# S5's sine and cosine tables made beside the MLP, and its pairs begun earlier, in a two-block layer on one core

## The chip, the cores and the metric

One core of a Trainium2 chip runs the whole program in one launch. TensorE (PE in the rows; PEld is its weight load) multiplies, VectorE (DVE), ScalarE (ACT) and GpSimd (POOL) work elementwise, and SyncE (SP) issues transfers. The metric is the device time of one execution in microseconds, as the median of several runs.

## The reference, cut to what matters

256 tokens of width 2048 go through two blocks in float32. The first has mixers, an MLP (2048 to 8192 and back) and a gated embedding; the second has an mLSTM and an S5 layer side by side and a mixture of experts. Only S5 and the place where its tables are made change:

```python
dt = exp(log_dt); mag = exp(lam_re * dt)
ar, ai = mag * cos(lam_im * dt), mag * sin(lam_im * dt)
fr, fi = ...                        # from ar, ai, lam_re, lam_im
xr, xi = u @ (B scaled by fr, fi)   # 64 groups of 16 inputs and 64 states
s[t] = (ar + i*ai) * s[t-1] + x[t]  # complex scan over 256 tokens
y = sr @ c_re - si @ c_im + d * u
```

The kernel turns the complex scan into two real ones: it multiplies x[t] by the conjugate of the angle factor exp(i*angle*t), scans the real and the imaginary part with mag alone, and multiplies the result by exp(i*angle*t) again (the rotation). That needs the sine and cosine of angle*t for every state and token. None of it depends on the tokens' values.

## The kernel before

All large weights come as **units** of 128x1024 floats (512 KB) through one ordered list. For unit n, SyncE loads it into one of 4 slots of `raw`, in order, once the slot's last unit has its low part; ScalarE copies it to a rounded high part `w_hi` (L1862), VectorE subtracts to get the low part `w_lo` (L1033), and TensorE multiplies high and low (L485). `w_hi` and `w_lo` have 3 buffers each. So while TensorE works on unit n, ScalarE and VectorE make unit n+2, and the buffers of n+2 come free when unit n-1 is done.

Every engine has one program in order. Small work is put **beside** the units by generators: after each unit's `ahead(n)` an engine takes one step of each generator up to its next `yield`.

S5 has 4096 states, handled as 16 **pairs** of two 128-row blocks (`PAIRS`). A pair needs:

- ScalarE: angle times token number (L2206, two), two sines (L2216, L2217), and a square and a scaling that turn a half-angle sine into a cosine (L2219, L2221); VectorE, in between, subtracts the whole turns (L1514 and a product, L1427).
- TensorE: the input product into PSUM banks 3 and 4, from the inputs `u2`.
- VectorE: four products of table and PSUM, two sums (L1494 to L1499, and L1427, the helper `product`), and four scans (L1509).
- GpSimd: the rotation, six operations on 128x512 (L2445 to L2452).
- TensorE: the output product (`s5_out`) into bank 5, and for every second pair VectorE adds `d * u` (L1522).

The inputs are the four groups `g_u2` of four units each. Behind them come 64 units (`g_qk2` with `g_v2` or `g_o2`, eight groups of four and four), and the 16 pairs run beside these, one pair in four units. VectorE's convolution of `g_qk2`'s results (L1532, six operations in a row) also falls there. Between the first and the second group of `g_u2` ScalarE and VectorE make the layer's constants (`s5_constants`, with ScalarE at L2190 to L2194); GpSimd then scales C (L2431 to L2440). Then a small unit `n_gates2` and S5's gated output (GLU) follow.

The sines, the angles and GpSimd's buffers are two deep, so the sines of pair p+1 wait for the rotation of pair p-1, and the scans of pair p wait for the rotation of pair p-1.

Of the kernel before, what the change touches and what calls it, by code (L numbers as in the profile page):

```python
# [17 lines left out]
P = 128  # L18
SEQ = 256
# [33 lines left out]
STRIDE = 3  # L53
BUDGET = 26605
# [35 lines left out]
def build(nc, A, out):  # L90
    with ExitStack() as ctx:
# [21 lines left out]
        scratch = nc.dram_tensor("scratch_bias", [NH, 8, 384], F32, kind="Internal").ap()  # L113
        gelu_dram = nc.dram_tensor("scratch_gelu", [NKEY // 2, P, 2 * SEQ], F32, kind="Internal").ap()
# [30 lines left out]
        def two(v):  # L145
# [14 lines left out]
        params_in, small_in, lru_in, rel_stored, bias_in, p_in, params2_in, keys_in = (  # L160
            sem(n) for n in "params_in small_in lru_in rel_stored bias_in p_in params2_in keys_in".split())
        table_made, rel_mm, cmp_bias_mm, rel_copied, cmp_bias_copied, pads_made, minus_abs, lambda_exp, lru_rates = (
            sem(n) for n in "table_made rel_mm cmp_bias_mm rel_copied cmp_bias_copied pads_made minus_abs lambda_exp lru_rates".split())
        lru_conv, lru_mm, lru_sig, lru_decay, lru_arg, lru_root, lru_drive, lru_gelu, lru_y = (
            sem(n) for n in "lru_conv lru_mm lru_sig lru_decay lru_arg lru_root lru_drive lru_gelu lru_y".split())
        small_copied, small_turned, windows_made, gates_made, hid_made, kc_mm, vc_mm, compressed = (
            sem(n) for n in "small_copied small_turned windows_made gates_made hid_made kc_mm vc_mm compressed".split())
# [4 lines left out]
        dt_made, angles_made, trig0_made, coef_made, c_scaled = (  # L172
            sem(n) for n in "dt_made angles_made trig0_made coef_made c_scaled".split())
        s5_angle, s5_turn, s5_trig, s5_bu, s5_bu_taken, s5_scanned, s5_rotated, s5_read_out, s5_y, conv_first, conv_done = (
            sem(n) for n in "s5_angle s5_turn s5_trig s5_bu s5_bu_taken s5_scanned s5_rotated s5_read_out s5_y conv_first conv_done".split())
        gates2_made, glu_in, glu_mm, glu_sig, glu_out, sig_o_made = (
            sem(n) for n in "gates2_made glu_in glu_mm glu_sig glu_out sig_o_made".split())
        log_f_made, forget_exp, decay_mm, decay_taken, diag_made, spread_mm, spread_taken, exponents_made, weights2_made = (
            sem(n) for n in "log_f_made forget_exp decay_mm decay_taken diag_made spread_mm spread_taken exponents_made weights2_made".split())
# [11 lines left out]
        gates_loaded = [sem(f"gates{i}_loaded") for i in range(2)]  # L191
        params2_total = 16 * (1 + 16 + 4 + 16)
# [119 lines left out]
        LRU_STEPS = 14  # L312
        AT_ROUTE = 8
# [75 lines left out]
        o_buf, hid_buf = phase(("mlp_out", KT * SEQ, F32), ("mlp_hidden", CHUNK * 2 * SEQ, F32R))  # L389
# [4 lines left out]
        pt = work[:, 0:512].rearrange("p (k t) -> p k t", k=2)  # L394
# [86 lines left out]
        def tensor_program(t):  # L481
# [106 lines left out]
            t.wait_ge(small_in, 80)  # L588
            t.wait_ge(table_made, 1)
            mm(psum[0:NH, 3, 0:384], tab, hot_rel, True, True).then_inc(rel_mm, 1)  # L590
            for i in range(TT * NCMP):
                made = mm(psum[:, 4, i * NH:(i + 1) * NH], hot_cmp[:, i, :], tab, True, True)
            made.then_inc(cmp_bias_mm, 1)
            def lru(hf):
                yield
                yield
                for i in range(4):
# [3 lines left out]
                    if f == 0:  # L601
                        t.wait_ge(lru_in, 32)
                    if f >= 2:
                        t.wait_ge(lru_sig, f - 1)
                    else:
                        t.wait_ge(cmp_bias_copied, 1)
# [52 lines left out]
            made.then_inc(kc_mm, 1)  # L659
# [5 lines left out]
            made.then_inc(vc_mm, 1)  # L665
# [137 lines left out]
            for i, g in enumerate(g_u2):  # L803
                gemm(g, x2, AT_N2 if i == 0 else None)

            def s5_out(p):
# [3 lines left out]
                zr, zi = state[p % 2]  # L810
# [9 lines left out]
            def s5():  # L820
                for p in range(-1, PAIRS + 1):
                    nxt = p + 1
                    yield
                    yield
                    yield
                    if p >= 1:
                        s5_out(p - 1)
                    if nxt < PAIRS:
                        if nxt == 0:
                            t.wait_ge(params2_in, params2_total)  # L830
                            t.wait_ge(*evicted(g_u2[-1]))
                        else:
                            t.wait_ge(s5_bu_taken, nxt)
                        for j in range(2):
                            i = 2 * nxt + j
# [5 lines left out]
                    yield  # L841

            beside = s5()
            for p in range(8):
                next(beside, None)
# [6 lines left out]
            next(beside, None)  # L852
# [167 lines left out]
        def vector_program(v):  # L1020
# [84 lines left out]
            def softplus_neg(dst, x, neg, e, z, z2, exp_made):  # L1105
# [4 lines left out]
                v.wait_ge(exp_made, 1)  # L1110
# [34 lines left out]
            for i, g in enumerate(g_u):  # L1145
# [3 lines left out]
            v.wait_ge(rel_mm, 1)  # L1149
            v.tensor_copy(rel, psum[0:NH, 3, 0:384]).then_inc(*up(rel_copied))  # L1150
            v.wait_ge(cmp_bias_mm, 1)
            v.tensor_copy(bias_cmp.rearrange("p a b c -> p (a b c)"),
                          psum[:, 4, 0:TT * NCMP * NH]).then_inc(*up(cmp_bias_copied))
            softplus_neg(spl[0], col("lru_lambda", 0, 8), *spl[1:], lambda_exp)
# [240 lines left out]
            for c in range(MLP_CHUNKS):  # L1395
                for i, g in enumerate(g_w1[c]):
                    pass_units(g, rest)
                    rest = hidden_pair(i, g)
# [3 lines left out]
            for _ in rest:  # L1402
                pass
# [1223 lines left out]
```

## Time and profile before

| | |
|---|---|
| median of 3 runs | 3653.8 us (3653.53 to 3656.64) |
| the profiled execution | 3656.53 us, its span 3654.4 us |
| TensorE busy over the span | 3379.7 us (92%), mean granted clock 0.969 |
| VectorE, ScalarE, GpSimd busy | 2317.9, 1614.8, 210.9 us |

### The profile page before, as it was taken

What the parts mean: (1) busy time and instruction counts of PE and PEld (TensorE: products, weight loads), DVE (VectorE), ACT (ScalarE), POOL (GpSimd) and SP (SyncE); (2) the same over time, 40 slices, a digit from 0 to 9 for tenths busy, and PEclk for the clock granted to TensorE, in tenths of its full rate; (3) what the DMA queues carried; (4) which work ended last, traced back from release to release, by engine and by line L of the source; (5) the groups of instructions that cost most, each with busy time, mean ns of one, the idle gap of its engine ahead of it and who ended that gap; (6) DMA issues with size and microseconds to landing.
All of it is one profiled execution on the core that took longest, in us unless ns stands there. A gap on an engine that the chain in (4) does not pass through costs nothing.

```text
span 3654.4 us, 51513 instructions
## 1 busy us (share of the span) xinstructions
PE 3379.7 (92%) x21172; PEld 3013.3 (82%) x21172; DVE 2317.9 (63%) x3139; ACT 1614.8 (44%) x2086; POOL 210.9 (6%) x125
## 2 busy tenths in 40 slices
PE   6997879999999988877787899999999999999997
PEld 6997767888888887866777888888888888888886
DVE  4564546654565455789844779987655566666664
ACT  3553434444444444443343344444444444444443
POOL 0000100000000000445400000000000000000000
PEclk9998999999999999988899999999999999999999
DMA  5553124555555553422323456666777767777663
GB/s 165 153 178 109 58 93 142 188 185 185 189 190 184 179 160 125 133 93 93 105 83 110 144 185 208 197 222 226 233 236 231 249 235 239 232 236 234 229 201 130
DMA packets 211394, 636.64 MB, mean 174 GB/s; under 512 B 36886, under 2 KB 55991, under 8 KB 208951
## 3 DMA queue, kind: packets, MB, share of 16 engines
q1 hardware_dynamic: 192256, 611.01, 51.3%
q10 hardware_dynamic: 18904, 22.34, 1.9%
q8 instruction: 167, 2.74, 0.3%
q14 instruction: 67, 0.55, 0.0%
HBM read 597.41 MB, written 35.85 MB: 173 GB/s over the span
## 4 chain that ended last, share of the span: by engine, by line
PE 79%; DVE 14%; ACT 4%; issue 1%; DMA 1%; ACTq 0%; DVEq 0%; SPq 0%
PE psum L485 79%; DVE w_lo L1033 3%; ACT w_hi L1862 1%; DVE mixers L1427 1%; DVE mixers L1532 1%; DVE mixers L1509 1%; DVE xs L1066 1%; ACT mixers L2039 1%; DVE x L1055 1%; DVE mixers L1514 1%; DVE rstd L1049 0%; ACT sq L1875 0%; DVE routing L1726 0%; PE psum L489 0%; DVE mixers L1494 0%
## 5 line engine op out<-in xcount | busy, mean ns | idle before, releaser
L485 PE MATMUL psum<-x,w_hi 128*128 128x256 f32 (+2 forms) x8256 | 2253.2, 346 | 128.4 <-DVE w_lo L1033 61.3
L1033 DVE TENSOR_TENSOR w_lo<-raw,w_hi 128x1024 fp32r<-128x1024 f32 x1050 | 1324.9, 1263 | 1122.3 <-ACT w_hi L1862 1121.0
L1862 ACT ACTIVATE w_hi<-raw 128x1024 fp32r<-128x1024 f32 x1050 | 1109.3, 1058 | 1519.6 <-PE psum L485 1492.6
L485 PE MATMUL psum<-x,w_lo 128*128 128x256 f32 x6176 | 1755.8, 284 | 0.0
L485 PEld LDWEIGHTS psum<-x,w_hi 128*128 128x128 f32 (+1 forms) x8256 | 1451.0, 194 | 335.9 <-DVE w_lo L1033 69.8
L485 PEld LDWEIGHTS psum<-x,w_lo 128*128 128x128 f32 x6176 | 1191.7, 193 | 0.6
L485 PE MATMUL psum<-mlp_hidden,w_hi 128*128 128x512 f32 x1024 | 363.5, 398 | 0.0
L485 PE MATMUL psum<-expert_hidden,w_hi 128*128 128x512 f32 x1024 | 361.9, 397 | 0.0
L485 PE MATMUL psum<-mlp_hidden,w_lo 128*128 128x256 f32 x1024 | 288.2, 281 | 0.0
L485 PE MATMUL psum<-expert_hidden,w_lo 128*128 128x256 f32 x1024 | 288.2, 281 | 0.0
L485 PEld LDWEIGHTS psum<-expert_hidden,w_hi 128*128 128x128 f32 x1024 | 192.2, 188 | 47.5
L485 PEld LDWEIGHTS psum<-mlp_hidden,w_hi 128*128 128x128 f32 x1024 | 192.3, 188 | 47.4
L485 PEld LDWEIGHTS psum<-mlp_hidden,w_lo 128*128 128x128 f32 x1024 | 193.1, 189 | 0.2
L485 PEld LDWEIGHTS psum<-expert_hidden,w_lo 128*128 128x128 f32 x1024 | 193.0, 189 | 0.0
L485 PE MATMUL psum<-sq,const 128*128 128x256 f32 x256 | 71.5, 418 | 59.0 <-ACT sq L1875 59.0
L485 PE MATMUL psum<-mixers 32*128 32x256 f32 (+8 forms) x624 | 107.6, 375 | 7.8 <-DVE mixers L1498 4.9
L485 PEld LDWEIGHTS psum<-sq,const 128*128 128x128 f32 x256 | 48.2, 205 | 73.5 <-ACT sq L1875 33.2
L1901 ACT ACTIVATE half<-psum 128x512 f32<-128x512 f32 x176 | 102.1, 580 | 14.8 <-PE psum L485 14.8
L485 PE MATMUL psum<-w_hi,x 128*128 128x256 f32 x384 | 80.6, 305 | 30.4 <-DVE w_lo L1033 29.8
L485 PEld LDWEIGHTS psum<-w_hi,x 128*128 128x128 f32 x384 | 67.1, 210 | 34.0 <-DVE w_lo L1033 29.8
L485 PEld LDWEIGHTS psum<-mixers 128*128 128x128 f32 (+4 forms) x624 | 66.2, 171 | 31.8 <-issue 8.6
L1884 ACT ACTIVATE x<-xs 128x512 fp32r<-128x512 f32 x72 | 45.6, 634 | 66.7 <-DVE xs L1066 42.2
(294 smaller groups left out, 2108.8 us busy)
## 6 DMA issues: line engine op xcount, KB each, us to landing
raw<-in_mlp_w SPq DMA_DIRECT2D x256, 512.0 KB, 3.5
raw<-in_peer_u SPq DMA_DIRECT2D x256, 512.0 KB, 4.2
raw<-in_peer_v SPq DMA_DIRECT2D x256, 512.0 KB, 4.2
raw<-in_w_in SPq DMA_DIRECT2D x128, 512.0 KB, 3.6
raw<-in_w_out SPq DMA_DIRECT2D x64, 512.0 KB, 3.5
raw<-in_ple_gate SPq DMA_DIRECT2D x32, 512.0 KB, 3.9
raw<-in_wq SPq DMA_DIRECT2D x32, 512.0 KB, 3.5
scratch_gelu<-expert_gelu SPq DMA_DIRECT2D x64, 256.0 KB, 2.3
```

What stands on the lines that cost most here:

```text
L485: return t.matmul(o, l, r, start=start, stop=stop)
L1033: v.tensor_tensor(lo, raw[:, m % SLOTS, 0:units[m][1]], hi.bitcast(F32), ALU.subtract).then_inc(*up(lo_made))
L1055: v.tensor_tensor(dst[:, i:i + 2, 1, :], two(src), dst[:, i:i + 2, 0, :].bitcast(F32), ALU.subtract).then_inc(*up(al_made))
L1066: made = v.scalar_tensor_tensor(out=xs[:, k, j * SEQ:(j + 1) * SEQ], in0=src[:, i + j, :], scalar=col(gain, i + j), in1=rstd[:, :], op0=AL ...
L1427: return v.tensor_tensor(o, a, b, op)
L1509: made = v.tensor_tensor_scan(o[:, s], m, z[:, s], 0.0, ALU.mult, ALU.add)
L1514: v.tensor_scalar(f2, f1, magic, magic, ALU.add, ALU.subtract).then_inc(*up())
L1532: v.scalar_tensor_tensor(out=o, in0=pad[:, k:k + SEQ], scalar=col("conv_qk", KT * k + i), in1=o, op0=ALU.mult, op1=ALU.add).then_inc(*up(c ...
L1862: a.activation(halves_of(m)[0], raw[:, m % SLOTS, 0:units[m][1]], ACT.Copy).then_inc(*up(hi_made))
L1884: a.activation(dst[:, i:i + 2, 0, :], two(src), ACT.Copy).then_inc(*up(ah_made))
L1901: a.activation(two(half[:, g.half % 2, :]), products(g, 1), ACT.Copy).then_inc(*up(half_out))
L2039: made = a.activation(pr[:, i, :], pr[:, i, :], ACT.Exp, bias=mx[:, j:j + 1], accum_out=sm_[:, j:j + 1])
```

## The change

1. The tables leave the S5 stage. A generator `s5_tables` on ScalarE and one on VectorE run beside the MLP's units: first the constants (9 units), then one pair in 6 units. SyncE stores each finished table (512 KB) to DRAM, and later loads it, four units apart, into one of 3 buffers (`TRIGS`), ahead of the pair that uses it.
2. GpSimd scales C as soon as S5's parameters have landed, in the gated embedding's stage, since the constants are there.
3. The pairs begin at the second group of `g_u2`; a pair waits only for the group of inputs that it reads. The output product of pair p moves to the second unit of pair p+2, and there is one pair in four units to the end.
4. The scans write over their input; GpSimd's rotation of pair p waits for the scans of p and for the first product of pair p+1 (`s5_begun`), and is written with fewer buffers.
5. The convolution is split: one half at a time, four units apart.
6. Some semaphores are merged (the same waits under other names).

```diff
-        t1, t2, w1, w2, f1, f2 = hold[:6]
-        trig = [(hold[6], hold[7]), (spare[0], spare[1])]
-        state = [(hold[8], spare[2]), (spare[3], work[:, 1024:1536])]
+        trig = [(hold[2 * i], hold[2 * i + 1]) for i in range(TRIGS)]
+        state = [(hold[6], hold[7]), (spare[0], spare[1])]
+        turned_re = [spare[2], spare[3]]
...
 TensorE
             def s5():
+                for p in range(PAIRS + 3):
+                    if p < PAIRS:
+                        if p == 0:
                             t.wait_ge(params2_in, params2_total)
-                            t.wait_ge(*evicted(g_u2[-1]))
                         else:
+                            t.wait_ge(s5_bu_taken, p)
+                        if p % 4 == 0:
+                            t.wait_ge(*evicted(g_u2[p // 4]))
...                        (the input products of pair p)
                     yield
+                    if 2 <= p < PAIRS + 2:
+                        s5_out(p - 2)
+                    yield
+                    yield
+                    yield
             beside = s5()
+            for i, g in enumerate(g_u2):
+                gemm(g, x2, AT_N2 if i == 0 else None, beside if i else None)
...
 VectorE
+            def s5_tables():
...                        (the constants, cut by 9 yields)
+                for p in range(PAIRS):
+                    yield
+                    v.wait_ge(s5_angle, p + 1)
+                    v.wait_ge(*mine.now)
+                    v.tensor_scalar(f2, f1, magic, magic, ALU.add, ALU.subtract).then_inc(*up())
+                    yield
+                    product(f1, f1, f2, ALU.subtract).then_inc(*up(s5_turn))
+                    yield
...                        (three more yields)
             def s5():
+                for p in range(PAIRS + 3):
...                        (d * u of an earlier pair)
+                    yield
+                    yield
+                    if p < PAIRS:
+                        v.wait_ge(trig_loaded[p % TRIGS], 16 * (p // TRIGS + 1))
                         v.wait_ge(s5_bu, p + 1)
                         if p >= 2:
                             v.wait_ge(s5_read_out, p - 1)
+                        v.tensor_tensor(two(t1), two(cs), br, ALU.mult).then_inc(*up(s5_begun))
                         v.tensor_tensor(two(t2), two(sn), bi, ALU.mult).then_inc(*up())
                         product(zr, t1, t2, ALU.add).then_inc(*up())
...
                     yield
...
-                            for o, z in ((w1, zr), (w2, zi)):
-                                made = v.tensor_tensor_scan(o[:, s], m, z[:, s], 0.0, ALU.mult, ALU.add)
+                            for z in (zr, zi):
+                                made = v.tensor_tensor_scan(z[:, s], m, z[:, s], 0.0, ALU.mult, ALU.add)
                         made.then_inc(*up(s5_scanned))
                     yield
...
 ScalarE, beside the MLP
+                for p in range(PAIRS):
+                    for j in range(2):
+                        made = a.activation(f1[:, j * SEQ:(j + 1) * SEQ], con("time"), ACT.Copy, scale=phi[:, i:i + 1])
+                    made.then_inc(*up(s5_angle))
+                    yield
+                    yield
+                    yield
+                    a.wait_ge(s5_turn, p + 1)
+                    if p >= 2:
+                        a.wait_ge(trig_stored[p % 2], 16 * (p // 2))
+                    a.activation(sn, f1, ACT.Sin, scale=below)
+                    a.activation(cs, f1, ACT.Sin, scale=below / 2).then_inc(*up())
+                    yield
+                    a.activation(cs, cs, ACT.Square).then_inc(*up())
+                    yield
+                    a.activation(cs, cs, ACT.Identity, scale=-2.0, bias=1.0).then_inc(*up(s5_trig))
+                    yield
...
 GpSimd
+                e.wait_ge(s5_scanned, p + 1)
+                if p + 1 < PAIRS:
+                    e.wait_ge(s5_begun, p + 2)
+                if p >= 2:
+                    e.wait_ge(s5_read_out, p - 1)
+                e.tensor_tensor(o, cs, w1, ALU.mult).then_inc(*up())
+                e.wait_ge(*mine.now)
+                e.tensor_tensor(w1, sn, w1, ALU.mult)
+                e.tensor_tensor(cs, cs, w2, ALU.mult).then_inc(*up())
+                e.wait_ge(*mine.now)
+                e.tensor_tensor(sn, sn, w2, ALU.mult)
+                e.tensor_tensor(w1, w1, cs, ALU.add).then_inc(*up())
+                e.wait_ge(*mine.now)
+                e.tensor_tensor(o, o, sn, ALU.subtract).then_inc(*up(s5_rotated))
...
 SyncE
+            table_stores = {g_w1[0][0].units[0] + TABLES_AT + TABLE_UNITS * p + 12: p for p in range(PAIRS)}
+            table_loads = {g_u2[0].units[0] + 4 * p + 7: p for p in range(PAIRS)}
+            def bring_tables(n):
+                if n in table_stores:
+                    s.wait_ge(s5_trig, p + 1)
+                    s.dma_start(trig_dram[p], trig_out[p % 2]).then_inc(trig_stored[p % 2], 16)
+                if n in table_loads:
+                    if p == 0:
+                        s.wait_ge(c_scaled, 1)
...
+                    if p >= TRIGS:
+                        s.wait_ge(s5_rotated, p - TRIGS + 1)
+                    s.dma_start(mix2[:, temp2 + 1024 * (p % TRIGS):temp2 + 1024 * (p % TRIGS) + 1024],
+                                trig_dram[p]).then_inc(trig_loaded[p % TRIGS], 16)
```

## Rows read from the trace of the kernel before

**Rows 1.** Windows: MLP, gated embedding, S5's inputs, S5's pairs (busy us of each engine).

```profile
573.00:1299.00 726.00, 725.75 (x4116) 632.51 (x4117) 390.65 (x375) 313.37 (x343) 0.00 (x0) 1.00 0.56 184
1334.00:1416.00 82.00, 79.78 (x662) 79.41 (x661) 43.38 (x43) 33.25 (x37) 0.00 (x0) 1.00 0.70 192
1440.00:1500.00 60.00, 53.70 (x427) 53.00 (x428) 37.70 (x50) 26.91 (x34) 21.50 (x7) 0.94 0.51 163
1500.00:1829.00 329.00, 246.63 (x1706) 221.82 (x1705) 294.36 (x307) 125.09 (x186) 152.75 (x96) 0.87 0.30 96
```

**Rows 2.** Waits, 1500 to 1829 us: who waited for whom, total us, times, longest.

```profile
PE psum L485 <- DVE w_lo L1033: 77.3, 31, 9.7
```

**Rows 3.** VectorE's lines: ns min/median/max, first and last start (L1033 from 1490 to 1810 us).

```profile
L1494 DVE TENSOR_TENSOR mixers<-mixers,psum x16: 686/689/692, 1501.5 to 1800.0; 128x512 f32<-128x512 f32 x16
...
L1514 DVE TENSOR_SCALAR mixers<-mixers x16: 427/1537/1554, 1493.0 to 1789.6; 128x512 f32<-128x512 f32 x16
...
L1033 DVE TENSOR_TENSOR w_lo<-raw,w_hi x60: 1201/1275/2324, 1491.7 to 1808.8; 128x1024 fp32r<-128x1024 f32 x60
...
L1522 DVE SCALAR_TENSOR_TENSOR mixers<-mixers,cols,psum x8: 468/470/476, 1561.2 to 1827.6; 128x256 f32<-128x256 f32 x8
...
L1509 DVE TENSOR_TENSOR_SCAN mixers<-work,mixers x48: 664/667/694, 1509.6 to 1806.5; 128x256 f32<-128x256 f32 x48
```

**Rows 4.** Timeline of VectorE through one pair (start us, us).

```profile
1620.62 1.32 DVE L1033 TENSOR_TENSOR w_lo<-raw,w_hi 128x1024 fp32r<-128x1024 f32 x1 [3.49 <-ACT w_hi L1862]
1622.08 0.69 DVE L1494 TENSOR_TENSOR mixers<-mixers,psum 128x512 f32<-128x512 f32 x1
...
1626.05 1.22 DVE L1033 TENSOR_TENSOR w_lo<-raw,w_hi 128x1024 fp32r<-128x1024 f32 x1
1627.37 2.44 DVE L1509 TENSOR_TENSOR_SCAN mixers<-work,mixers 128x256 f32<-128x256 f32 x4
1629.92 1.55 DVE L1514 TENSOR_SCALAR mixers<-mixers 128x512 f32<-128x512 f32 x1
1631.39 2.29 DVE L1033 TENSOR_TENSOR w_lo<-raw,w_hi 128x1024 fp32r<-128x1024 f32 x1
```

**Rows 5.** Timeline of GpSimd: first and last of that pair's six operations.

```profile
1629.89 1.29 POOL L2445 TENSOR_TENSOR mixers<-mixers 128x512 f32<-128x512 f32 x1 [9.03 <-DVE mixers L1509]
...
1638.72 1.29 POOL L2452 TENSOR_TENSOR mixers<-mixers 128x512 f32<-128x512 f32 x1
```

**Rows 6.** Groups of ScalarE's instructions by line, 1490 to 1810 us: table work.

```profile
L2206 ACT ACTIVATE mixers<-const,work 128x256 f32<-128x256 f32 x32 | 14.6, 503 | 0.6
...
L2216 ACT ACTIVATE mixers<-mixers 128x512 f32<-128x512 f32 x16 | 10.1, 632 | 134.0 <-DVE mixers L1427 134.0
```

**Rows 7.** Timeline: TensorE's wait behind the constants, and GpSimd's first scaling of C.

```profile
1458.08 0.50 PEld L485 LDWEIGHTS psum<-x,w_hi 128*128 128x128 f32 x2 [6.50 <-DVE w_lo L1033]
...
1457.04 2.76 POOL L2431 TENSOR_TENSOR mixers<-mixers,work 128x1024 f32<-128x1024 f32 x1 [40.34 <-DVE work L1427]
```

**Rows 8.** Timeline of ScalarE: first input group taken, one high part, last unit's result taken.

```profile
1446.06 0.60 ACT L1895 ACTIVATE mixers<-psum 128x512 f32<-128x512 f32 x1 [1.76 <-PE psum L485]
...
1626.73 1.06 ACT L1862 ACTIVATE w_hi<-raw 128x1024 fp32r<-128x1024 f32 x1 [3.31 <-PE psum L485]
...
1829.06 0.60 ACT L1895 ACTIVATE mixers<-psum 128x512 f32<-128x512 f32 x1 [2.65 <-PE psum L485]
```

**Rows 9.** Chain that ended last (start us, us): 19 units of the gated embedding's stage.

```profile
1359.47 54.99 PE psum L485 x456
```

**Rows 10.** Timeline of TensorE: one pair's input products.

```profile
1790.17 1.14 PE L485 MATMUL psum<-mixers 32*128 32x256 f32 x8
```

**Rows 11.** Timeline of TensorE: a restart after an idle gap.

```profile
1799.93 0.51 PE L485 MATMUL psum<-x,w_hi 128*128 128x256 f32 x2 [2.67 <-DVE w_lo L1033]
```

**Rows 12.** Windows behind two such restarts: the last three figures are clock, DMA, GB/s.

```profile
1780.60:1786.40 5.80, 5.80 (x27) 5.80 (x28) 5.56 (x8) 0.28 (x1) 0.00 (x0) 0.50 0.51 181
...
1800.40:1803.80 3.40, 3.40 (x18) 3.40 (x17) 3.30 (x6) 0.00 (x0) 0.00 (x0) 0.50 0.45 154
```

More of the change, by code:

```diff
@@ L53 @@
 STRIDE = 3
+TRIGS = 3
 BUDGET = 26605
@@ L191, in build @@
         gates_loaded = [sem(f"gates{i}_loaded") for i in range(2)]
+        trig_stored = [sem(f"trig{i}_stored") for i in range(2)]
+        trig_loaded = [sem(f"trig{i}_loaded") for i in range(TRIGS)]
         params2_total = 16 * (1 + 16 + 4 + 16)
@@ L393, in build @@
         emb, sig = cut(emb_buf, KT * SEQ, KT, SEQ), cut(emb_buf, 2 * KT * SEQ, KT, SEQ)
-        pt = work[:, 0:512].rearrange("p (k t) -> p k t", k=2)
+        pt = cut(mlp_side, 5600, 2, SEQ)
+        trig_out = [mlp_side[:, 1024 * i:1024 * i + 1024] for i in range(2)]
+        f1, f2 = mlp_side[:, 2048:2560], mlp_side[:, 2560:3072]
         mix2, = phase(("mixers_2", 26572, F32))
@@ L1476, in vector_program @@
-            for i, g in enumerate(g_u2):
-                pass_units(g)
-                if i == 0:
-                    s5_constants()
-            def s5():
-                for p in range(-1, PAIRS + 1):
-                    k, nxt = p % 2, p + 1
-                    sn, cs = trig[k]
-                    zr, zi = state[k]
-                    now, forward = 0 <= p < PAIRS, nxt < PAIRS
-                    if now:
+            def s5():
+                for p in range(PAIRS + 3):
+                    if p >= 3 and (p - 3) % 2:
+                        f = (p - 3) // 2
+                        v.wait_ge(s5_read_out, p - 2)
+                        v.scalar_tensor_tensor(out=u2[:, f, :], in0=u2[:, f, :], scalar=col("s5_d", f),
+                                               in1=psum[:, 5, 0:SEQ], op0=ALU.mult, op1=ALU.add).then_inc(*up(s5_y))
+                    yield
+                    yield
+                    if p < PAIRS:
+                        sn, cs = trig[p % TRIGS]
+                        zr, zi = state[p % 2]
@@ L1533, in conv, with convolve_pair @@
                                            op0=ALU.mult, op1=ALU.add).then_inc(*up(conv_done if k == 3 else None))
-            beside = s5()
-            for p in range(8):
-                next(beside, None)
-                pass_units(g_qk2[p], beside)
-                conv(2 * p)
-                conv(2 * p + 1)
-                pass_units(g_v2[p][0] if p < 4 else g_o2[p - 4], beside)
-            next(beside, None)
+            def convolve_pair(p):
+                yield
+                conv(2 * p)
+                yield
+                yield
+                yield
+                yield
+                conv(2 * p + 1)
+                yield
+            beside, rest = s5(), iter(())
+            for i, g in enumerate(g_u2):
+                pass_units(g, *([beside] if i else []))
+            for p in range(8):
+                pass_units(g_qk2[p], beside, rest)
+                for _ in rest:
+                    pass
+                rest = convolve_pair(p)
+                pass_units(g_v2[p][0] if p < 4 else g_o2[p - 4], beside, rest)
+            for _ in rest:
+                pass
             small_copy(n_gates2, 8, 7)
@@ L2248, in scalar_program @@
                     g, f = g_o2[p - 4], 2 * (p - 4)
-                    pass_units(g, beside)
+                    pass_units(g)
                     evict(g, flat(sig_o[:, f:f + 2, :]))
-            next(beside, None)
             ahead(n_gates2)
-            for _ in beside:
-                pass
             a.wait_ge(s5_y, PAIRS // 2)
```

308 lines of the change are left out of this document (140 added, 168 removed).

## The prediction

> **What bounds the kernel now.** I began with busy time and clock by stage [rows 1]. In the MLP and the gated embedding TensorE is busy for 725.75 of 726 us and 79.78 of 82 at clock 1.00: there TensorE sets the pace, and the others have room. In the S5 stage it turns round: TensorE is busy for 246.63 of 329 us at 0.87, VectorE for 294.36. The waits say through what: TensorE waited 77.3 us for low parts [rows 2]. S5's pairs, not the weights, set the pace there; the first product of a pair started at 1501.5 us for the first and 1800.0 for the last [rows 3], so a pair took 298.5 / 15 = 19.9 us. Four units of TensorE alone are 4 x 2.89 us, since 19 units ran in 54.99 [rows 9], and with a pair's products 13.8 (below). The excess over that is what a change here can win: (19.9 - 13.8) x 16, nearly 100 us.
>
> The timeline shows why VectorE is that busy. L1514 takes 0.43 us at best and 1.54 in the median, a low part 1.20 at best and up to 2.32 [rows 3]. In the pair shown, GpSimd starts at 1629.89 and VectorE's L1514 at 1629.92; GpSimd's operation lasts 1.29 us and VectorE's ends 0.3 us behind it; then the low part takes 2.29 instead of 1.22 [rows 4, 5]. The two engines take turns: a VectorE operation that meets GpSimd pays about 1 us. But L1522, with one input in PSUM, is never slow (468 to 476 ns), nor is L1494 (686 to 692) [rows 3]. Whether scans pay can't be seen: GpSimd starts behind them, and none took over 694 ns.
>
> **Tables beside the MLP.** What moves for each pair: on ScalarE two angles of 0.503 us and four operations of 0.63 [rows 6], 3.5 us; on VectorE 0.43 and 0.69, 1.1 us. Over 16 pairs that is 56 and 18 us. ScalarE is busy for 313 of the MLP's 726 us and VectorE for 391 [rows 1], and at most two operations of a pair fall in one unit (4116 matmuls, 16 a unit, make 2.82 us a unit). I cost them at nothing. What hides them is the one unit that the splitting runs ahead; without this cover they cost up to 56 + 18 = 74 us. The sixteen stores and later loads of 512 KB stand in SyncE's queue ahead of weight loads: a store waits for a table that ScalarE finished a unit earlier, a load for a rotation that began three units of VectorE's program earlier (some 14 us, against 10.4 for the rotation, below); DMA is busy for 0.56 and 0.30 of these stages. Nothing.
>
> **C scaled earlier.** The first of GpSimd's seven operations waited 40.34 us for the constants [rows 7]. Now they run while TensorE sets the pace in the gated embedding, and VectorE pays there: 43 of 82 us busy leave room for some, not for all of seven collisions. I take +2 us, between 0 and 7 x 0.9 = 6.
>
> **The start.** TensorE had waited 6.50 us behind the constants [rows 7]; this goes. The first input group is complete at 1446.06 us [rows 8]. From there: its copy 0.6, the input product 1.1 [rows 10], two units of 2.89, one high part 1.06 [rows 8], and from the low part's start to the first product 1.46 [rows 4]: 1446.1 + 0.6 + 1.1 + 5.8 + 0.1 + 1.06 + 1.46 = 1456.2 us, against 1501.5. The next pair follows at TensorE's pace, 4 x 2.89 + 1.1 = 12.7 later, at 1468.9.
>
> **The pace X of the other 14 pairs.** Two limits.
>
> VectorE: 294.36 / 16 = 18.4 us a pair now. Gone are L1514 and the product behind it with their collisions, 1.12 + 2.1. The rotation now meets other operations. It starts 0.7 us into a pair: its first operation meets the first sum (0.6), the third the second sum (0.9), the fourth the next low part (1.1, as now), and the fifth and sixth meet scans, where L1514 and low parts stood. If scans pay, 18.4 - 3.2 + 1.5 + 2.0 = 18.7; if not, 16.7.
>
> The Trainium skill (SBUF — State Buffer, Who interferes with whom) says that a VectorE instruction with two SBUF inputs contends with a GpSimd instruction that reads SBUF, that the second to issue blocks until the first is done, and that one with at most one SBUF input doesn't. The trace agrees for L1033 and L1522 [rows 3]; of scans, which have two, no row shows it; by the rule VectorE's limit is 18.7 and not 16.7. It speaks against the change: the rotation moves from free operations onto the scans.
>
> A loop: the output product of pair p-2 stands in TensorE's queue ahead of the second unit of pair p, and all units are queued behind it. It waits for the rotation that VectorE lets begin one pair earlier, and three units before. TensorE reaches it after three units and 1.1 us, 9.8 us; the rotation takes longer. Then the unit behind it must end before its buffers take the high part that VectorE needs in the next round. Once round: low part to first product 1.46, the product 0.69, signal 0.08 [rows 4, 5], rotation 10.4, signal and output product 1.2 (eight instructions like [rows 10]), unit 2.89, high part with signals 1.2: 17.9 us. The rotation: six times 1.29 unhindered [rows 5] is 7.7, and the pair shown needed 10.1 (1629.89 to 1640.01); the new collisions with two sums, a low part and a scan add 0.55 + 0.55 + 1.05 + 0.55 to 7.7. Between 7.7 and 10.4 I take 10.4, being nearest to the row.
>
> And the clock: X less 13.8 leaves TensorE idle for about 4 us before that output product. Behind a gap of 2.67 us [rows 11] the clock was 0.50 for 3.4 us, in another place for 5.8 [rows 12]. The output product fills 1.1 of it, and half of the rest is lost: 1.2 us, or 2.4. So the loop gives 17.9 with the clock held, 19.1 or 20.3 without. I take 19.1, just over VectorE's limit.
>
> **The end.** From the first product of pair 15: 0.8 to the rotation of pair 14, which takes 10.4; its output product 1.2; eleven units 31.8; the clock 1.2; the last output product 1.1: 46.5. The last unit's result was taken at 1829.06 [rows 8]; what follows (the small unit, the GLU) stays as it is.
>
> **The sum.** The last unit ends at 1468.9 + 14 X + 46.5 = 1515.4 + 14 X, the saving is 1829.1 - 1515.4 - 2 - 14 X = 311.7 - 14 X. With X = 19.1 it is 44.3 us. The profiled execution took 3656.5 (2.1 of it outside the span) and would take 3612; it lies 2.7 above the median, and from the median 3653.8 I get 3610. So most of the gain is the earlier start, and little the pace.
>
> **The rivals.**
>
> *The pace falls further.* If the clock holds, X = 17.9: saving 61, 3593. If the rotation also runs nearly unhindered (7.7), the loop is 15.2 and VectorE's 16.7 decides, provided that scans don't pay: saving 78, 3576. For it: VectorE loses 17 us of work and more, and four of its products read PSUM. Against it: the row of the collided rotation, and gaps no shorter than the 2.67 that lost the clock.
>
> *The pace stays or gets worse.* Clock at 0.50 for all of 5.8 us, X = 20.3: saving 27.5, 3626; a rotation that also meets the convolution adds 0.5, X = 20.8: 3633. No gain is left at X = 22.3, that is, if the rotation took 13.6 us.
>
> *The MLP pays, and it is slower.* ScalarE's high part of unit n+2 stands behind a table step, which waits for VectorE's step, which stands behind a low part. If the one unit ahead doesn't absorb that, TensorE, with 0.25 us idle in all 726 now [rows 1], waits 16 times for up to 4.6 us. All of it gives 3610 + 74 = 3684; it decides from 44.3 / 16 = 2.8 us a table. Against it: both engines are over 46% idle there.
>
> *It doesn't do what it says:* the early pairs only fill VectorE earlier, and the end moves little. That is X near 22.3, 3654.
>
> **Chances.** X from 18.4 to 20.0 (3600 to 3622), the forecast: 0.45. Faster pace: 0.26. Slower pace but faster than now: 0.19. No change: 0.03. Slower, by the MLP or X over 22.8: 0.07. 0.2%, 7 us, is about what a measurement of this kernel can tell from no change. So faster 0.90, same 0.03, slower 0.07. The range 3572 to 3632 reaches from X = 16.4 to 20.7 and leaves out under 2 in 10.
>
> **What would show it.** Right: TensorE still busy for all of the MLP; no wait behind constants among S5's inputs; the first product of a pair about 45 us earlier; TensorE waiting for GpSimd or the low part once a pair, with the clock at 0.50 behind it; L1509 with a maximum over 1 us; 19 us from pair to pair. Wrong: pairs at 14 to 17 us, the rotation done before TensorE asks for it, scans at 0.67 throughout, or gaps in the MLP in a rhythm of six units.

## The result, and the profile after

The changed kernel takes 3633.69 us (3632.05 to 3635.42, four runs), the kernel before on the same chip 3653.66: a ratio of 0.9942, 95% interval 0.993 to 0.9953. That is faster by 20 us; 44 were forecast, and the time lies 1.7 us above the range. The profiled execution took 3635.42 us, its span 3633.3.

The windows of the changed kernel, of the stretches of [rows 1] (busy us of TensorE, its weight loads, VectorE, ScalarE, GpSimd; then clock, DMA share, GB/s):

```profile
573.00:1299.00 726.00, 724.51 (x4125) 631.15 (x4125) 417.76 (x443) 370.27 (x446) 0.00 (x0) 1.00 0.60 196
1334.00:1416.00 82.00, 79.16 (x654) 78.41 (x654) 50.70 (x41) 33.77 (x36) 20.00 (x7) 1.00 0.67 187
1440.00:1500.00 60.00, 53.05 (x408) 49.23 (x408) 45.06 (x51) 21.60 (x24) 13.87 (x10) 0.97 0.48 167
1500.00:1829.00 329.00, 257.31 (x1843) 228.48 (x1843) 260.27 (x272) 95.93 (x118) 138.37 (x87) 0.90 0.38 124
```

ScalarE's 57 us more in the MLP and VectorE's 27 more are the moved work on the tables and the constants; TensorE stays busy for all but 1.5 us. The last window now begins in the third pair and ends 20 us behind the stage, so its sums don't compare directly. From 1560 to 1700 us, in the midst of the pairs, VectorE is busy for 114.68 of 140 us: it is not full any more.

```profile
1560.00:1700.00 140.00, 106.73 (x750) 94.77 (x749) 114.68 (x118) 33.70 (x41) 61.31 (x39) 0.88 0.39 128
```

Who was waited for from 1500 to 1829 us (the view of [rows 2]):

```profile
PE psum L494 <- DVE mixers L1513: 39.9, 7, 7.9
PE psum L494 <- POOL mixers L2491: 16.5, 7, 2.4
PE psum L494 <- DVE work L1530: 10.9, 12, 1.3
```

The low part's 77.3 us are gone. In their place stands, seven times, VectorE's operation that adds d*u to a finished output (L1513, in the kernel before L1522; there is one for every two pairs), and, seven times, GpSimd's last rotation operation. VectorE's lines, as in [rows 3] (L1526 is the first product of a pair, L1539 the scans):

```profile
L1526 DVE TENSOR_TENSOR mixers<-mixers,psum x16: 687/689/690, 1462.8 to 1758.4; 128x512 f32<-128x512 f32 x16
...
L1513 DVE SCALAR_TENSOR_TENSOR mixers<-mixers,cols,psum x8: 468/469/473, 1526.7 to 1801.3; 128x256 f32<-128x256 f32 x8
...
L1539 DVE TENSOR_TENSOR_SCAN mixers<-work,mixers x64: 657/664/1692, 1468.0 to 1770.0; 128x256 f32<-128x256 f32 x64
```

From first product to first product the sixteen pairs take 13.0, 18.8, 18.7, 22.9, 17.3, 23.4, 17.3, 23.3, 18.7, 22.9, 17.3, 23.2, 18.6, 22.8, 17.3 us. From the fourth on, long ones of 22.8 to 23.4 take turns with short ones of 17.3 or 18.7. The mean of the last fourteen is (1758.4 - 1475.8) / 14 = 20.19, where 19.1 was forecast. VectorE and GpSimd in one short pair, of 17.3 us (timelines; [rows 4, 5] before):

```profile
1575.56 1.23 DVE L1040 TENSOR_TENSOR w_lo<-raw,w_hi 128x1024 fp32r<-128x1024 f32 x1 [5.35 <-ACT w_hi L1893]
1576.92 0.69 DVE L1526 TENSOR_TENSOR mixers<-mixers,psum 128x512 f32<-128x512 f32 x1
...
1578.24 1.34 DVE L1403 TENSOR_TENSOR mixers<-mixers,work 128x512 f32<-128x512 f32 x1
1579.62 0.69 DVE L1403 TENSOR_TENSOR mixers<-mixers,psum 128x512 f32<-128x512 f32 x1
1580.22 0.68 DVE L1530 TENSOR_TENSOR work<-mixers,psum 128x512 f32<-128x512 f32 x1
1580.94 1.56 DVE L1403 TENSOR_TENSOR mixers<-mixers,work 128x512 f32<-128x512 f32 x1
1582.42 2.31 DVE L1040 TENSOR_TENSOR w_lo<-raw,w_hi 128x1024 fp32r<-128x1024 f32 x1
1584.76 4.42 DVE L1539 TENSOR_TENSOR_SCAN mixers<-work,mixers 128x256 f32<-128x256 f32 x4
1589.10 2.33 DVE L1040 TENSOR_TENSOR w_lo<-raw,w_hi 128x1024 fp32r<-128x1024 f32 x2
1591.36 1.51 DVE L1549 SCALAR_TENSOR_TENSOR mixers<-mixers,cols 128x256 f32<-128x256 f32 x3
1592.85 1.23 DVE L1040 TENSOR_TENSOR w_lo<-raw,w_hi 128x1024 fp32r<-128x1024 f32 x1
1594.20 0.69 DVE L1526 TENSOR_TENSOR mixers<-mixers,psum 128x512 f32<-128x512 f32 x1
```

```profile
1577.74 1.29 POOL L2483 TENSOR_TENSOR mixers<-mixers 128x512 f32<-128x512 f32 x1 [13.32 <-issue]
...
1585.94 1.53 POOL L2491 TENSOR_TENSOR mixers<-mixers 128x512 f32<-128x512 f32 x1
```

GpSimd's rotation now runs from 1577.74 to 1587.47, 9.7 us, and what it meets on VectorE pays as forecast: the sums 1.34 and 1.56, the low part 2.31, four scans 4.42 instead of 2.44. From first product to first product VectorE has no idle time in this pair. The loss stands ahead of the first row, at the end of a long pair: VectorE waits 5.35 us for a high part, ScalarE, which makes it, waits for a unit's end, and that unit is late because TensorE's output product ahead of it had waited 4.10 us for d*u (timeline of TensorE's output products, with the gap ahead of each):

```profile
1567.78 1.08 PE L494 MATMUL psum<-mixers 128*32 128x256 f32 x4 [4.10 <-DVE mixers L1513]
...
1587.52 0.85 PE L494 MATMUL psum<-mixers 128*32 128x256 f32 x6 [2.37 <-POOL mixers L2491]
...
1608.13 1.07 PE L494 MATMUL psum<-mixers 128*32 128x256 f32 x4 [5.49 <-DVE mixers L1513]
...
1772.29 0.65 PE L494 MATMUL psum<-mixers 128*32 128x256 f32 x2 [7.85 <-DVE mixers L1513]
```

```profile
1567.78:1573.22 5.44, 5.44 (x24) 4.21 (x25) 2.35 (x4) 0.00 (x0) 0.00 (x0) 0.50 0.79 258
1587.52:1590.53 3.01, 3.01 (x24) 2.41 (x25) 3.01 (x5) 0.00 (x0) 0.00 (x0) 1.00 0.07 29
1628.13:1632.58 4.45, 4.45 (x25) 3.17 (x25) 4.42 (x7) 0.00 (x0) 0.00 (x0) 0.64 0.22 51
```

The output products write one bank of PSUM. That of an even pair begins a new block, and so it also waits, behind GpSimd's rotation, until VectorE has taken the block before. VectorE does that only at the first step of the next pair's group, behind the products, the low part and the scans of this one. Behind the long gap the clock is 0.50 and 24 matmuls take 5.44 us instead of 3.01. The output products of the odd pairs, and of pair 0, wait for GpSimd alone, for 2.36 to 2.39 us. Where the clock behind that is 1.00, as at 1587.52, the pair takes 17.3 us; where it is partly lost, as at 1628.13, it takes 18.6 to 18.8, in all eight of the last fourteen intervals that are short. The ends, on ScalarE's timeline:

```profile
1300.39 1.28 ACT L1911 ACT_TABLE_LOAD   x1
...
1452.43 0.60 ACT L1926 ACTIVATE mixers<-psum 128x512 f32<-128x512 f32 x1 [1.75 <-PE psum L494]
...
1809.02 0.60 ACT L1926 ACTIVATE mixers<-psum 128x512 f32<-128x512 f32 x1 [1.47 <-PE psum L494]
...
1827.63 1.05 ACT L1893 ACTIVATE w_hi<-raw 128x1024 fp32r<-128x1024 f32 x1
```

The first input group is taken at 1452.43 (1446.06 before, [rows 8]), the last unit's result at 1809.02 (1829.06). The first high part behind the stage begins at 1827.63, in the kernel before at 1847.67.

### The profile page after: what moved, and what is told of

Its sections match the earlier page's. It is cut to its first block, busy times and chain, and to the rows that moved or that the text cites. A ratio compares the mean times of both kernels' runs of the same rounds, so it can differ in the third digit from the quotient of the medians.

```text
span 3633.3 us, 51581 instructions
## 1 busy us (share of the span) xinstructions
PE 3376.0 (93%) x21172; PEld 3008.4 (83%) x21172; DVE 2308.7 (64%) x3139; ACT 1617.0 (45%) x2087; POOL 208.8 (6%) x125
## 4 chain that ended last, share of the span: by engine, by line
PE 47%; DVE 4%; ACT 1%; issue 0%; DVEq 0%; ACTq 0%
PE psum L494 47%; DVE w_lo L1040 1%; ACT w_hi L1893 0%; DVE mixers L1539 0%; DVE routing L1757 0%; DVE mixers L1403 0%; DVE routing L1403 0%; DVE routing L1765 0%; DVE xs L1073 0%; DVE h L1686 0%; DVE x L1062 0%; DVE h L1874 0%; ACT sq L1906 0%; PE psum L498 0%; ACT xs L2334 0%
## 5 line engine op out<-in xcount | busy, mean ns | idle before, releaser
L1040 DVE TENSOR_TENSOR w_lo<-raw,w_hi 128x1024 fp32r<-128x1024 f32 x1050 | 1308.6, 1248 | 1117.0 <-ACT w_hi L1893 1115.2
L494 PE MATMUL psum<-mixers 128*32 128x256 f32 (+8 forms) x656 | 118.3, 399 | 75.3 <-DVE mixers L1513 39.9
L494 PEld LDWEIGHTS psum<-mixers 64*128 64x128 f32 (+4 forms) x656 | 70.2, 171 | 100.2 <-issue 50.6
```

The lines of the kernel that those rows point to most:

```text
L494: return t.matmul(o, l, r, start=start, stop=stop)
L1040: v.tensor_tensor(lo, raw[:, m % SLOTS, 0:units[m][1]], hi.bitcast(F32), ALU.subtract).then_inc(*up(lo_made))
```

## The experiments

All start from the changed kernel, and each time is a median beside the kernel before on the same chip (3654.1 us for experiments 1 to 4, 3651.7 for 5, 6, 8 and 9, 3653.7 for 7 and 10).

**1. A second bank for the output products.**

```diff
-                if p >= 2 and p % 2 == 0:
-                    t.wait_ge(s5_y, p // 2)
+                if p >= 4 and p % 2 == 0:
+                    t.wait_ge(s5_y, p // 2 - 1)
...
-                    o = psum[a:a + 32, 5, 0:SEQ]
+                    o = psum[a:a + 32, 5 + p // 2 % 2, 0:SEQ]
... (VectorE's d*u reads the same bank)
```

> The output products of successive input blocks go to PSUM banks 5 and 6 in turn, so that the product of an even pair no longer waits for VectorE's d*u of the block before. Theory A (the loop through d*u sets every second pair at 23.3 us): these pairs fall to the 17.3 us of the others, TensorE's gaps of 5.5 us shrink to about 2.4, and 7 x 4 to 6 us go: 3592 to 3606 us. Theory B (the rotation is late and d*u is only the last thing named): gaps stay over 4 us, less than 10 us goes: 3624 to 3634 us. Theory C (VectorE's collisions with GpSimd are the bound): pairs become equal at about 20 us and the time stays within 5 us of 3634.

Measured: 3606.28 us, ratio 0.986 (0.9844 to 0.9877). TensorE's waits from 1500 to 1740 us:

```profile
PE psum L494 <- POOL mixers L2491: 27.2, 13, 2.4
PE psum L494 <- DVE work L1530: 12.4, 13, 1.3
```

L1513 is gone from the list, and behind the first interval all are 17.3 to 18.8 us. The wait for the block before cost 27 us, by the medians. GpSimd's rotation begins as late as in the changed kernel, so its late start isn't what made the long pairs.

**2. GpSimd's wait for the products begun taken out**, so that the rotation stands right behind its own scans.

```diff
-                if p + 1 < PAIRS:
-                    e.wait_ge(s5_begun, p + 2)
```

> GpSimd's rotation of a pair no longer waits for the first product of the next pair; it starts right behind its scans. Theory A (the loop through d*u, which does not contain the rotation's start, sets the even pairs): even pairs stay at 21 to 23.5 us, the scans run at 0.67 us again, low parts and convolutions take the collisions; within 10 us of 3634. Theory B (the late rotation sets the pace): the gaps before the output products go in all pairs, 20 to 50 us faster, 3584 to 3614 us.

Measured: 3606.44 us, ratio 0.9871 (0.9855 to 0.9888); intervals of 19.0 to 19.2 from the sixth on, and 13.4 to 18.5 ahead of them, so that the last pair begins at 1733.6 us (1734.8 in experiment 1). No scan is over 692 ns any more; instead the convolution's median (L1549) is 1402 ns, in the changed kernel 485. Without collisions on products and scans, d*u comes 8.7 us behind the first product of its pair (the rows below), in the changed kernel 13.3 (1607.52 less 1594.20). These 4.6 us are most of the 4.1 to 5.7 that TensorE had waited for it inside the row of pairs: for the most part it was these collisions that made d*u late. Theory A had expected the even pairs to stay long, and missed that. Theory B's time and its vanished gaps came, but this edit takes away two things at once, the late rotation and the collisions; experiments 1 and 5, which leave the rotation late, tell them apart.

```profile
1618.93 0.69 DVE L1526 TENSOR_TENSOR mixers<-mixers,psum 128x512 f32<-128x512 f32 x1
...
1627.63 0.47 DVE L1513 SCALAR_TENSOR_TENSOR mixers<-mixers,cols,psum 128x256 f32<-128x256 f32 x1
```

TensorE now waits at another place, the input product, for the products taken (31.8 us in 12 waits, [rows 10] is that instruction):

```profile
1603.13 0.80 PE L494 MATMUL psum<-mixers 32*128 32x256 f32 x2 [3.22 <-DVE work L1530]
```

**3. Both.**

> Both edits: two banks for the output products, and the rotation right behind the scans. Theory A: the rotation is done long before TensorE asks, no gap is left before output products, and VectorE with its collisions sets 16.5 to 18 us a pair: 3580 to 3605 us, within 10 us of the two banks alone. Theory B: clearly faster than the two banks alone, by 15 us or more.

Measured: 3606.87 us, ratio 0.987 (0.9854 to 0.9887). Nothing is added: the steady intervals are 19.0 to 19.2, not the 16.5 to 18 of theory A, and TensorE waits 32.7 us, 12 times, for the products taken. Where GpSimd doesn't wait for the products begun, this third wait sets the pace; with the second bank alone it was 12.4 us.

**4. The clock held over the gap:** 36 matmuls whose result nobody reads, ahead of an even pair's output product.

```diff
+                for _ in range(36 if p >= 2 and p % 2 == 0 else 0):
+                    mm(psum[:, 6, 0:SEQ], x2[:, 0, 0, 0:P], x2[:, 0, 0, :], True, True)
```

> The changed kernel with 36 dummy products of 128x128 by 256 (about 4.3 us at full clock, into an unused PSUM bank) put in TensorE's queue ahead of the wait of each even pair's output product; nothing else is changed and the dummies are not read. If the clock at 0.50 behind the 5.5 us gaps costs 2.3 us each time and lies on the loop: 7 x 2.3 = 16 us faster, 3618 us, and the unit behind the gap takes 2.9 us and not 5.2. If the clock is not on the path: no change, 3634 us. If the dummies delay the output products: slower.

Measured: 3625.99 us, ratio 0.9917 (0.9901 to 0.9934), 7.7 us under the changed kernel. The gap is 1.2 us, the 24 matmuls behind it take 3.0, and the long intervals fall from 23.3 to 20.7 to 21.0. So of about 5 us that a long interval has over a short one, half was the clock and half the wait itself. The time gained less than expected; the profile shows why in part: in its profiled execution the gated embedding took 5.3 us longer than in the changed kernel (130.2 for 124.9 us over the 32 high parts from the MLP's last one on), which the edit doesn't touch.

```profile
1609.76 0.81 PE L494 MATMUL psum<-mixers 128*32 128x256 f32 x5 [1.21 <-DVE mixers L1515]
```

**5. d*u right behind the products of the odd pair**, in the one bank, instead of in the next pair's group.

```diff
-                    if p >= 3 and (p - 3) % 2:
-                        f = (p - 3) // 2
-                        v.wait_ge(s5_read_out, p - 2)
-                        v.scalar_tensor_tensor(out=u2[:, f, :], ...
... (behind the second sum of the products)
+                    if p >= 3 and p % 2:
+                        f = (p - 3) // 2
+                        v.wait_ge(s5_read_out, p - 1)
+                        v.scalar_tensor_tensor(out=u2[:, f, :], ...
```

> Edit: the d*u operation of a pair of blocks moves from the first step of the next pair's group on VectorE to right behind that group's products; one bank for the output products, as in the changed kernel. Theory A (the even pairs wait for d*u, which stands too far back in VectorE's order): the gap of 5.5 us ahead of every second output product falls to about 2.4, the intervals between first products become 17.3 to 18.8, and the time is that of the two banks, 3600 to 3612. Theory B (what helped there was the second bank itself, whenever d*u is done): the gap stays and the time stays at 3630 to 3636.

Measured: 3600.67 us, ratio 0.9863 (0.9848 to 0.9878). Eleven of fourteen intervals are 17.3 to 17.6, the others 18.8. One operation, moved by half a pair, gives what the second bank gave: the order on VectorE was the fault. At 17.3 VectorE has hardly any idle time left.

**6. d*u early, and two sets of banks for the input products.**

```diff
-                        else:
-                            t.wait_ge(s5_bu_taken, p)
+                        elif p >= 2:
+                            t.wait_ge(s5_bu_taken, p - 1)
...
-                                made = mm(psum[:, 3 + j, c * SEQ:(c + 1) * SEQ], ...
+                                made = mm(psum[:, 3 + j + 3 * (p % 2), c * SEQ:(c + 1) * SEQ], ...
... (VectorE reads the same banks, with d*u as in experiment 5)
```

> Edit: d*u early as in the run before, and the input products of neighbouring pairs in two sets of banks (3, 4 and 6, 7), so that the input product of a pair waits for the products taken two pairs before; GpSimd's wait for the products begun stays. Theory A (with d*u early the loop is held by VectorE's own work with its collisions, some 17.3 to 18.8 us a pair): nothing more, 3600 to 3612. Theory C (TensorE's wait for the bank of the input products is the next loop in this order too): intervals of 16.7 to 17.3, 3585 to 3598.

Measured: 3613.46 us, ratio 0.9887 (0.9872 to 0.9903): slower than without the second set, and above the range of both theories. The steady intervals are 18.8. With its wait for the products gone, TensorE reaches the output product earlier and stands there in one piece:

```profile
1657.74 0.63 PE L494 MATMUL psum<-mixers 128*32 128x256 f32 x4 [3.27 <-POOL mixers L2491]
```

```profile
1657.74:1662.00 4.26, 4.26 (x25) 3.66 (x26) 4.26 (x6) 0.00 (x0) 0.00 (x0) 0.68 0.12 35
```

In experiment 5 the idle time of a pair was 2.37 and 0.83 us in two places, the clock behind them 1.00:

```profile
1661.07 0.63 PE L494 MATMUL psum<-mixers 128*32 128x256 f32 x4 [2.37 <-POOL mixers L2491]
...
1671.79 0.71 PE L494 MATMUL psum<-mixers 32*128 32x256 f32 x4 [0.83 <-DVE work L1525]
```

```profile
1661.07:1664.08 3.01, 3.01 (x24) 2.41 (x25) 3.01 (x5) 0.00 (x0) 0.00 (x0) 1.00 0.04 12
1671.79:1674.80 3.01, 3.01 (x24) 2.64 (x25) 3.01 (x2) 0.75 (x1) 2.93 (x3) 1.00 0.07 29
```

Here it is 3.27 in one, and the clock falls.

**7. The same, with 18 unread matmuls ahead of that wait**, in the free half of the output bank.

```diff
+                if p >= 2 and p % 2 == 0:
+                    t.wait_ge(s5_y, p // 2)
+                for _ in range(18):
+                    mm(psum[:, 5, SEQ:2 * SEQ], x2[:, 0, 0, 0:P], x2[:, 0, 0, :], True, True)
                 t.wait_ge(s5_rotated, p + 1)
-                if p >= 2 and p % 2 == 0:
-                    t.wait_ge(s5_y, p // 2)
```

> Edit: the two sets of banks for the input products with 18 matmuls ahead of each output product's wait for GpSimd's rotation, whose result in the free half of bank 5 nobody reads. Theory D (in the run with two sets of banks TensorE's idle time ahead of the output product is one stretch of 3.27 us and the clock falls to 0.55 behind it, where with one set it is 2.37 and 0.8 us and the clock holds; that alone makes 18.75 us a pair of 17.3): the idle time falls to about 1.2 us, the 24 matmuls behind it take 3.0 us, the intervals become 17.3, the time 3593 to 3602. Rival E (the earlier input product itself delays the loop, whatever the clock): the intervals stay at 18.7 and the time at 3608 to 3616.

Measured: 3591.4 us, ratio 0.9829 (0.9816 to 0.9843), the lowest time here. Twelve of the last fourteen intervals are 17.3, the other two 17.4 and 17.7.

```profile
1659.74 0.63 PE L494 MATMUL psum<-mixers 128*32 128x256 f32 x4 [1.16 <-POOL mixers L2493]
```

```profile
1659.74:1662.75 3.01, 3.00 (x24) 2.41 (x25) 3.01 (x5) 0.00 (x0) 0.00 (x0) 1.00 0.03 12
```

Only work that nobody needs was added, and it took 22 us off (21 by the ratios, the two having run on different chips): what experiment 6 had over 17.3 us a pair was the clock. From 1560 to 1700 us VectorE is busy for 137.19 of 140: it is now the limit there.

**8. d*u early, two sets of input banks, and no wait for the products begun** (the edits of 2, 5 and 6).

> Edit: d*u early, two sets of banks for the input products, and no wait of GpSimd for the products begun, so that its rotation stands right behind the scans it takes. Theory A (without the third wait, and with scans at 2.44 us for four again, VectorE's bare 16.7 us a pair is left): intervals of 16.5 to 17.5, 3580 to 3598. Rival (the collisions only move, from products and scans to the convolution and the low part, and hold VectorE as long): intervals of 18 to 19, 3600 to 3608, as with the wait alone removed.

Measured: 3592.03 us, ratio 0.9841 (0.9827 to 0.9854), not told apart from experiment 7. The intervals are 17.7 and 18.0, not below 17.5, and VectorE is busy for 137.47 of 140 us: of the expectation, the time of the one theory came with the mechanism of the other. The collisions have moved to the low parts and the convolution (timeline of VectorE):

```profile
1634.16 2.44 DVE L1539 TENSOR_TENSOR_SCAN mixers<-work,mixers 128x256 f32<-128x256 f32 x4
1636.52 3.44 DVE L1040 TENSOR_TENSOR w_lo<-raw,w_hi 128x1024 fp32r<-128x1024 f32 x2
1639.88 4.38 DVE L1549 SCALAR_TENSOR_TENSOR mixers<-mixers,cols 128x256 f32<-128x256 f32 x3
```

**9. S5 begun behind all of its inputs, as before the change.**

```diff
-                gemm(g, x2, AT_N2 if i == 0 else None, beside if i else None)
+                gemm(g, x2, AT_N2 if i == 0 else None)
...
-            table_loads = {g_u2[0].units[0] + 4 * p + 7: p for p in range(PAIRS)}
+            table_loads = {g_u2[0].units[0] + 4 * p + 19: p for p in range(PAIRS)}
```

> Edit: S5 begun behind all of the groups of its inputs, as before the change, and the loads of the tables later by as much; all else as changed. Theory A (the early start moves the whole row of pairs, whose pace doesn't depend on it): the first product at about 1501 instead of 1462.8, all later by 38.7, the time 3634 + 38.7 = 3672, above the kernel before, since the rotation one pair behind lengthens the tail from 29 to 50.6 us. Rival (the first pairs run faster with no units of the inputs between them, 13 us as the first interval of the changed kernel): three pairs by 6 us less, about 3650 to 3658.

Measured: 3637.26 us, ratio 0.9953 (0.9938 to 0.9968). Both theories missed. The medians don't tell it from the changed kernel (3630.9 to 3641.2 in four runs). In the profiled executions first and last pair start 34 to 35 us later, at the same pace, and yet the stage ends only 4.9 us later (1832.52 against 1827.63), of which 0.9 were there at the first high part of S5's inputs (VectorE's line, then its last d*u, then ScalarE):

```profile
L1526 DVE TENSOR_TENSOR mixers<-mixers,psum x16: 686/689/689, 1497.4 to 1792.1; 128x512 f32<-128x512 f32 x16
```

```profile
1815.52 0.48 DVE L1513 SCALAR_TENSOR_TENSOR mixers<-mixers,cols,psum 128x256 f32<-128x256 f32 x1 [4.37 <-PE psum L494]
```

```profile
1832.52 1.05 ACT L1893 ACTIVATE w_hi<-raw 128x1024 fp32r<-128x1024 f32 x1
```

Each pair carries four units, however long it takes. Begun early, S5 leaves twelve units to run alone behind it; begun late, the same twelve ran alone ahead of it, and 12 x 2.89 ([rows 9]) is 34.7 us. The early start moves them from one end to the other.

**10. C left unscaled**, but for one element.

```diff
-            e.tensor_tensor(c_tmp[0], c_re, frb, ALU.mult)
... (the six operations behind it)
+            e.tensor_scalar(c_im[:, 0, 0:1], c_im[:, 0, 0:1], -1.0, None, ALU.mult).then_inc(*up(c_scaled))
```

> Edit: GpSimd's scaling of C is left out but for one element, so C is used unscaled in S5's output. Theory (of the 4.6 us that the gated embedding takes longer in the changed kernel, about 2.6 are VectorE's collisions with this scaling and 2.0 the reload of ScalarE's table and what stands behind it): the stretch from the MLP's last unit to the first unit of S5's inputs, 120.2 us before and 124.9 changed, takes 122.2. Rival (the table reload brings all of it): it stays at 124.9.

Measured, in one profiled execution: 121.7 us for the 32 high parts, where it is 124.9 with the scaling and 120.2 before. In the ten profiled executions with the scaling the stretch took 124.5 to 125.5 us seven times and 127.3, 127.8 and 130.2 once each. So the scaling costs 3.2 us there by this one execution, sometimes more, and 1.5 stay. VectorE's sums with the embedding, first changed, then this run:

```profile
L1501 DVE TENSOR_TENSOR h<-h,embedding 128x512 f32<-128x512 f32 x7 | 6.5, 921 | 0.2
```

```profile
L1501 DVE TENSOR_TENSOR h<-h,embedding 128x512 f32<-128x512 f32 x7 | 4.9, 693 | 0.2
```

## Why the prediction was too low

By its own formula the saving was 311.7 - 14 X = 44.3 us; the trace gives 1829.06 - 1809.02 = 20.0. The 24.3 between are 14 x (20.19 - 19.1) = 15.3 in the pace, 4.6 at the first product (1462.8 against 1456.2 + 2), 0.3 at the second, and 4.1 at the end (50.6 against 46.5 from the first product of pair 15 to the last unit's result).

**The pace: the step that failed.** "It waits for the rotation that VectorE lets begin one pair earlier": for an even pair the output product waits for `s5_y` too, and that wait ended last all seven times, 39.9 us in all: in six of the last fourteen intervals and once behind them. I had put it at nothing; `s5_y` stands in no sum. The six take 22.8 to 23.4 us, 23.9 in all over six times 19.1. The other eight give back 8.8: they took 18.6 to 18.8 where the clock was partly lost behind the wait for GpSimd, near the 19.1 of the loop that I wrote down, and 17.3 where it held and 17.9 was forecast. In a pair of 17.3 VectorE has no idle time, so no run shows whether that loop alone would have allowed less. That the mean came near the rival's 20.3, and the time near the 3633 of X = 20.8, was luck for these rivals: the first had the clock at 0.50 for longer in every pair, the second a rotation longer than 10.4 us, and it took 9.7. Experiments 1 and 5 remove the wait in two ways and get 3606 and 3601. That the forecast's 3610 lies near them is luck in part too: the pace there is 18.3 and 17.6, faster than 19.1, and the start and the end are later than forecast.

**VectorE's limit** was put at 18.7 with paying scans, and measured at 17.3 (experiments 5 and 7). Scans do pay. The term that was too large is the base: before, the convolution collided with GpSimd (911 ns in the mean, 481 now, three a pair). These 1.3 us left with the rotation, and I had not taken them off. The rotation took 9.7 us for the 10.4 taken.

**The rule of the Trainium skill** (SBUF — State Buffer, Who interferes with whom), that a VectorE instruction with two SBUF inputs contends with a GpSimd instruction that reads SBUF, held for the scans, which before had shown nothing: 1692 ns at most, 694 in [rows 3]. It held for the convolution in experiment 2 too, while the products with one input in PSUM that ran beside the rotation, the rows at 1579.62 and 1580.22, took 0.69 and 0.68 us as ever. That one SBUF input never pays, as the prediction had it, is too wide: L1514 has one and paid ([rows 3], 0.43 to 1.54 us), and the page's sentence excepts the two-port modes. The rule spoke against the change, and it was for the most part what made d*u late.

**Tables beside the MLP** cost nothing, as forecast: 248 high parts of the MLP take 700.5 us, before 703.6. The 3 us are no gain of the change: of the kernels edited from it, six took 703.6 in their profiled executions and four 700.5. The cover held. But they left a cost just behind, which I had not counted: ScalarE's sine table was loaded in the MLP, so the root at the MLP's end needs a table load of 1.28 us (the row at 1300.39) that before it didn't. **C scaled earlier:** 2 us were taken from 0 to 6, and 3.2 measured (experiment 10); together with the 1.5 that stay, which hold the table load, 4.7.

**The start** has no wait for constants any more, as forecast: 1452.43 to 1462.8 is 10.4 us, 10.1 were worked out. Of the 4.6 us that it is late, 2.7 are the two costs just named less the 2 allowed; 1.7 were there already at the MLP's last units: 5.0 came from a stretch ahead of the MLP (below), and this execution's MLP took 3.2 less; 0.3 is its own.

**The end** was priced by the rotation of pair 14 (0.8 + 10.4). Its output product too waited for d*u: the gap of 7.85 us ends at 1772.29, and the 24 matmuls behind it take 5.44.

**"Most of the gain is the earlier start, and little the pace"** was wrong. With the late start (experiment 9) the stage still ends 1847.67 - 1832.52 = 15.2 us earlier than before the change: the first product 4.1 us earlier, 0.25 us less in each of 15 intervals (3.8), 27.6 to 23.4 us from the last pair's first product to the last d*u, and 3.1 behind it. The early start adds 4.9. My sum had an earlier start of 45.3 us (1456.2 for 1501.5) and an end longer by 17.4 (46.5 for 29.1). Between the late start and the early one, the last pair's first product moved by 33.7 us, and the stretch from there to the first high part behind the stage grew by 28.8 (69.3 for 40.4): nearly all of the head start is spent at the end.

## What to carry to other kernels

When a step is moved back by one round, write down every wait of the instruction that consumes it, and for each the operation that releases it with its place in its engine's order: the second wait costs nothing as long as the first ends later. A stage begun earlier gains only what it fills; if each round carries a fixed share of other work, that work is moved to the other end. And where two idle stretches become one, look at the clock behind it before counting the time as equal.

## What the hardware showed beyond that

Nearly the same idle time cost nothing in two pieces and 1.5 us a pair in one: 0.83 and 2.37 us with the clock at 1.00, 3.27 with 0.68 behind it. Behind gaps of about 2.4 us both were seen in the changed kernel, 24 matmuls in 3.0 or in 4.2 to 4.5 us; what decides there wasn't tried. Unread matmuls in the gap of 3.27 us took 22 us off a kernel.

One stretch ahead of the MLP, from about 275 us on, takes 82.3 to 82.9 us in the profiled executions of the kernel before and of six edited ones, and 88.7 in those of the changed kernel and of four edited ones; ScalarE's high part waits for a weight transfer there. So 6 us between two single executions say nothing, and the times of experiments 1, 2 and 3 are not told apart.
